# Products of a matrix of ones in front of TensorE's waits in a streaming encoder layer

### What is the reference?

```python
h = rmsnorm(x, norm_mix_g)
u = einsum('btd,dc->btc', h, w_in)            # 10 column groups
y_a = rglru(...); y_b = ssd(...); y_c = gated_delta(...); y_d = s5(...)
x = x + einsum('btc,cd->btd', concat(y_a, y_b, y_c, y_d), w_out)
x = x + cross_attend(rmsnorm(x, norm_cross_g), mem_k, mem_v, w_cq, w_co)   # 4 heads, 256 memory tokens
x = x + swiglu(rmsnorm(x, norm_ffn_g), w_gate, w_up, w_down)               # hidden 2816
y = rmsnorm(x, norm_final_g)
```

### What was edited?

Four places get products of the 128x128 matrix of ones with itself, in plain float32, into the bank that the section's own first product then overwrites. In `pe_columns` and `pe_stats` the wait for the bank now comes ahead of the other wait.

```diff
+        def pe_warm(eng, bank, times):
+            for _ in range(times):
+                eng.matmul(bank[:, 0:P], ones[:], ones[:], start=True, stop=True)
 
         def pe_columns(eng, i, s, n):
+            bank = pe_bank(eng, s.f)
+            if FIRST_OF_H[i] and s.kind in ("u", "w"):
+                pe_warm(eng, bank, 6)
+            elif s.p == 0 and s.kind in ("u", "k"):
+                pe_warm(eng, bank, 3)
             hi, lo = (v3(w, KD) for w in pe_weights(eng, s))
-            bank = pe_bank(eng, s.f)
...
                 bank = pe_bank(eng, s.f + j - js[0])
+                if s.kind == "s" and j == js[0] and (FIRST_OF_H[i] or s.p == 0):
+                    pe_warm(eng, bank, 4)
...
                 bank = pe_bank(eng, s.f + dd)
+                if dd == 0 and s.b == 0 and (s.kind == "vo" or s.a == len(BLOCKS) - 1):
+                    pe_warm(eng, bank, 6)
...
         def pe_stats(eng, s):
             n, cols_ = s.a, s.b
+            bank = pe_bank(eng, s.f)
+            if NS[s.ni][0] == "final":
+                pe_warm(eng, bank, 12 if NS[s.ni][1] in (0, NP - 2) else 0)
             eng.wait_ge(sq_used, SQ_COUNT[s.ni])
-            bank = pe_bank(eng, s.f)
```

### What does the profiler show before the change?

One profiled execution on the slowest core, in us unless ns is written; L12 is line 12 of the kernel. 1 busy time (PEld: TensorE's weight loads), 2 busy tenths in 40 slices (PEclk: granted clock), 3 DMA queues, 4 the chain that ended last, 5 costly groups with the idle time before them and its releaser, 6 DMA issues.

```text
span 3966.4 us, 67837 instructions
## 1 busy us (share of the span) xinstructions
PE 3585.8 (90%) x26310; PEld 3422.0 (86%) x26310; DVE 2192.2 (55%) x4725; ACT 1349.8 (34%) x2489; POOL 96.8 (2%) x319
## 2 busy tenths in 40 slices
PE   6779787888978999888999998999998999989998
PEld 6768786788878999888999988899988899989998
DVE  6556754358765666663655572655573555554323
ACT  5453434234534342422322332322332332322101
POOL 2200001000000000000000000000000000000000
PEclk9989897789989999999999999999999999999999
DMA  6767567657777677777566567566667465566776
GB/s 221 236 221 253 196 209 247 199 188 234 251 245 280 240 277 250 268 239 250 195 228 217 201 236 277 194 230 225 216 218 278 164 219 181 201 227 246 247 252 213
DMA packets 370432, 909.60 MB, mean 229 GB/s; under 512 B 34624, under 2 KB 173504, under 8 KB 369728
## 3 DMA queue, kind: packets, MB, share of 16 engines
q1 hardware_dynamic: 370112, 905.27, 66.5%
HBM read 730.56 MB, written 174.57 MB: 228 GB/s over the span
## 4 chain that ended last, share of the span: by engine, by line
PE 51%; issue 19%; DVE 12%; DMA 6%; ACT 5%; DVEq 3%; SPq 2%; POOLq 1%; ACTq 1%; POOL 0%; PEldq 0%; PEld 0%
PE banks L465 14%; PE banks L466 13%; PE banks L467 13%; PE banks L1623 2%; DVE wlo_sb L1127 2%; DMA wlo_sb<-kept_dram 2%; ACT whi_sb L935 1%; DMA kept_dram<-wlo_sb 1%; PE banks L883 1%; DMA ldb_sb<-y_dram 1%; DVE uc_sb L1219 1%; DVE m_p_sb L2230 1%; DVE m_p_sb L2200 1%; PE banks L1593 1%; DVE hl_sb L1146 1%
## 5 line engine op out<-in xcount | busy, mean ns | idle before, releaser
L465 PE MATMUL banks<-hh_sb,whi_sb 128*128 128x384 f32 (+1 forms) x3360 | 1157.4, 344 | 104.2 <-DVE wlo_sb L1127 29.7
L466 PE MATMUL banks<-hh_sb,wlo_sb 128*128 128x384 f32 (+1 forms) x3360 | 1122.0, 334 | 0.0
L467 PE MATMUL banks<-hl_sb,whi_sb 128*128 128x384 f32 (+1 forms) x3360 | 1120.6, 334 | 0.0
L465 PEld LDWEIGHTS banks<-hh_sb,whi_sb 128*128 128x128 f32 x3360 | 652.2, 194 | 134.8 <-DVE wlo_sb L1127 37.4
L466 PEld LDWEIGHTS banks<-hh_sb,wlo_sb 128*128 128x128 f32 x3360 | 653.5, 194 | 1.6 <-issue 0.5
L467 PEld LDWEIGHTS banks<-hl_sb,whi_sb 128*128 128x128 f32 x3360 | 651.5, 194 | 0.0
L465 PE MATMUL banks<-g_hi_sb,whi_sb 128*128 128x384 f32 (+2 forms) x1504 | 512.4, 341 | 57.5 <-DVE x_sb L1324 27.4
L466 PE MATMUL banks<-g_hi_sb,wlo_sb 128*128 128x384 f32 (+2 forms) x1504 | 497.6, 331 | 0.0
L467 PE MATMUL banks<-g_lo_sb,whi_sb 128*128 128x384 f32 (+2 forms) x1504 | 497.2, 331 | 0.0
L1324 DVE TENSOR_TENSOR x_sb<-x_sb,banks 128x384 f32<-128x384 f32 (+2 forms) x400 | 201.6, 514 | 281.7 <-PE banks L467 273.2
L465 PEld LDWEIGHTS banks<-g_hi_sb,whi_sb 128*128 128x128 f32 x1504 | 291.4, 194 | 73.0 <-DVE x_sb L1324 31.5
(11 more groups left out here) (442 smaller groups left out, 4916.9 us busy)
## 6 DMA issues: line engine op xcount, KB each, us to landing
whi_sb<-kept_dram SPq DMA_DIRECT2D x504, 512.0 KB, 3.9
wlo_sb<-kept_dram SPq DMA_DIRECT2D x504, 512.0 KB, 5.1
raw_sb<-w SPq DMA_DIRECT2D x176, 512.0 KB, 5.2
kept_dram<-whi_sb SPq DMA_DIRECT2D x112, 512.0 KB, 5.4
kept_dram<-wlo_sb SPq DMA_DIRECT2D x112, 512.0 KB, 6.4
uc_dram<-uc_sb SPq DMA_DIRECT2D x90, 192.0 KB, 2.7
ldb_sb<-x_t SPq DMA_DIRECT2D x64, 192.0 KB, 4.5
plain_sb<-w SPq DMA_DIRECT2D x32, 256.0 KB, 5.0
```

The source lines that it names most:

```text
L465: eng.matmul(out, xh, yh, start=first, stop=False)
L466: eng.matmul(out, xl, yh, start=False, stop=False)
L467: return eng.matmul(out, xh, yl, start=False, stop=last)
```

### How fast was the old version?

| what | value |
| --- | --- |
| median of three runs | 3968.19 us (3960.0 to 3970.13) |
| the profiled execution | 3968.14 us, its span 3966.4 us |
| TensorE products busy (PE) | 3585.8 us, 90% of the span, 26310 instructions |
| weight loads busy (PEld) | 3422.0 us |
| VectorE busy (DVE) | 2192.2 us, 55% |
| ScalarE busy (ACT) | 1349.8 us, 34% |
| granted TensorE clock, mean | 0.944 |
| chain that ended last | PE 51%, issue 19%, DVE 12%, DMA 6%, ACT 5% |

### What did the forecast say?

The prediction took TensorE to bound most of the kernel, with its clock behind waits as what the change can reach. Gains of 15 to 34 us less 10 to 20 us gave about 10 us faster: 3956 us, range 3930 to 3986.

### Did it help?

New time over old: 1.0052, so slower.

The kernel became slower: 3985.44 us (3975.41 to 3992.81, 6 runs) against 3969.01 us (3960.0 to 3973.6, 6 runs), a ratio of 1.0052 with an interval of 1.0035 to 1.0068. The forecast was 3956 us.

What follows compares the result with a forecast made beforehand.

Steps and rivals of the forecast that it cites:

- 15 to 34 us gained by a faster clock: Whole kernel: sets shorten idle gaps so TensorE's clock drops less, in the early stages and at waits behind 850 us.
- 10 to 20 us of added products on the path: Added products not falling into existing idle time, where awaited data is already there or comes in the middle of them.
- 40 to 90 us of added TensorE work: All added products together, most expected in idle time that exists anyway; a set of six covers 0.7 to 1.8 us.
- The count of 339: Number of added products, counted by the conditions of the diff, with nothing removed and no wait made shorter.
- The 18.6 us of waiting for g_lo: Behind 850 us, 7 waits; with 13.1 us in 7 for the normalised input, about 8 long enough to drop the clock.
- The price of one product: One plain float32 product estimated at 0.11 to 0.15 us at full clock, twice that at half.
- the early stages: Between 400 and 700 us, clock 0.85, TensorE busy 239 of 300 us: an estimated gain of 10 to 20 us.
- the later waits: Behind 850 us, waits for g_lo and the normalised input: gaps shortened rather than closed, gaining 5 to 14 us.
- the gap of 5.05 us: TensorE idle until g_lo arrives, clock back by about 1610.3: roughly 3.6 us at half pace, losing about 1.7 us.
- The other side: Data mostly there already, clock drops anyway after the sets, products on the path for 25 us: 3993 us; chance of slower 0.20.
- The step from an idle gap to products at half pace: Mechanism at the g_lo gap: last product before lasts 0.34 us, TensorE idles 5.05 us, products behind last 0.52 us.

### Why was the prediction wrong?

The forecast was 3956 us, a little faster than before: 15 to 34 us gained by a faster clock, less 10 to 20 us of added products on the path. Both terms failed. The products cost more than that at 18 places alone, and the gain did not appear.

**The main cause.** Of the 74 sets of products of ones, 18 sets of six stand in front of products that take gated rows (the first of each pair of `vo` sections, and the last block of `d`), and the rows are already there. At 15 of these places TensorE had been idle for at most 0.3 us before the change, so there was no idle time to fill, and each set delays everything behind it by about 1.36 us. Shown by the runs: with these sets left out and the others kept, the kernel took 3967.81 us (ratio to the kernel before 1.0007, interval 0.9996 to 1.0018); with these sets alone it took 3994.16 us (1.0062, 1.0041 to 1.0084); with twice as many products in them 4006.12 us (1.0097, 1.0076 to 1.0119).

**The products were counted as mostly hidden.** The prediction took 40 to 90 us of added TensorE work, of which 10 to 20 us would lie on the path, and 15 to 34 us of gain against it. The count of 339 was right, and 62.9 us of busy time lies in the range. The part on the path was mis-sized: these 18 sets alone cost 24.6 us by the ratio. It could have been read from the trace before: a sum of waits over a stretch says nothing of the place of a set. The 18.6 us of waiting for g_lo, the low part of the gated rows, had been taken as time that the sets would fill. But they fall mostly inside products and sections that get no set: the four gaps of 5.05, 4.01, 3.91 and 1.09 us (at 1607, 2227, 2838 and 3489 us) are 5.04, 3.99, 3.90 and 1.08 us after the change.

**The price of one product.** The prediction read four records of plain float32 products in 0.61 us as four products, and estimated 0.11 to 0.15 us for one. Here 339 products leave 678 records, so a product is two. With twelve products at one of the 18 places the set held TensorE for 2.70 us, with six for 1.36 us; the second six took 1.34 us, 0.22 us for each product at full clock, one and a half to two times the estimate. All 339 are about 75 us by that price, so it is partly luck that the total lay in the range, whose upper part was meant for products at half pace. By the Trainium skill, "FP8 and Floating Point Precision", section "TensorE Precision Notes", a true float32 product takes four passes through the array. The trace agrees roughly: products of the split operands with 384 columns follow each other every 0.177 us, so four passes of 128 columns would be an estimated 4 x 128 / 384 x 0.177 = 0.24 us, against 0.22 us measured.

**The gain was expected in time and showed only in the clock.** The prediction put 10 to 20 us on the early stages and 5 to 14 us on the later waits. With the 231 other products alone the kernel was 0.07% slower than before, within the noise, although the mean clock rose from 0.944 to 0.947. This is the larger of the two misses: even without the 18 costly sets nothing is gained, net of what the other products cost. In the first 300 us, where 111 of them stand, the clock rose from 0.89 to 0.91, but the work behind hardly came earlier. The row of 544 of the mixer's products, of the kernel after (count; shortest, median and longest ns; first and last start):

```profile
L1628 PE MATMUL banks<-m_p_sb,mixc_sb x544: 272/273/423, 307.7 to 3509.8; 128*32 128x128 f32 x182
```

The first of them starts at 307.7 us, in the kernel before at 309.8 us, and with the 231 products alone at 309.0 us. With the 18 sets alone, which add nothing before 668 us, it starts at 311.7 us, so single executions differ by as much. In that stretch TensorE still waits for split weights; that they pace it is argued from the waits, and no run took them away. The waits of TensorE in the first 300 us (us in total, times, longest), before and then after:

```profile
PE banks L465 <- DVE wlo_sb L1127: 30.2, 15, 7.7
PE banks L465 <- DVE hl_sb L1146: 19.5, 5, 11.0
```

```profile
PE banks L465 <- DVE hl_sb L1161: 16.9, 5, 7.5
PE banks L465 <- DVE wlo_sb L1142: 15.7, 9, 6.1
```

These waits became shorter by 17.1 us in sum, with products of ones in their place, and the work behind started hardly earlier.

**A faster clock also brings the next wait forward.** At the first section on a new input the blocks are awaited one after another, in the middle of the products. Timeline of TensorE (start, us, instruction, idle before it), before and then after:

```profile
2415.50 0.41 PE L465 MATMUL banks<-hh_sb,whi_sb 128*128 128x384 f32 x1 [2.00 <-DVE hl_sb L1144]
...
2421.56 0.69 PE L465 MATMUL banks<-hh_sb,whi_sb 128*128 128x384 f32 x1 [3.34 <-DVE hl_sb L1144]
```

```profile
2427.93 1.50 PE L727 MATMUL banks<-ones_sb 128*128 128x128 f32 x12
2430.09 0.41 PE L465 MATMUL banks<-hh_sb,whi_sb 128*128 128x384 f32 x1 [0.66 <-DVE hl_sb L1159]
...
2437.14 0.69 PE L465 MATMUL banks<-hh_sb,whi_sb 128*128 128x384 f32 x1 [5.24 <-DVE hl_sb L1159]
```

The set cuts the first wait from 2.00 to 0.66 us, the products behind it run at full pace, and TensorE then stands 5.24 us instead of 3.34 us at the next block, behind which it runs at half pace again. From the first product on the input to that block it is 6.06 us before and 7.05 us after. Of the 1.90 us of longer wait, 0.91 us is pace that turned into waiting. The other 0.99 us is a later block: ScalarE, which makes its high part, waited 5.80 us instead of 4.81 us for its load from device memory. Why the load came later is open. The rows of ScalarE, before and then after:

```profile
2420.40 1.52 ACT L974 ACTIVATE hh_sb<-ldb_sb 128x384 fp32r<-128x384 f32 x3 [4.81 <-DMA ldb_sb<-y_dram]
```

```profile
2435.98 1.55 ACT L989 ACTIVATE hh_sb<-ldb_sb 128x384 fp32r<-128x384 f32 x3 [5.80 <-DMA ldb_sb<-y_dram]
```

At 1804 us the same kind of set did win: 6.05 us between the same two products became 5.35 us, and the product behind the second wait took 0.44 us in place of 0.69 us. Over the 231 products outside the 18 sets such wins and the costs even out, as the ratio of 1.0007 says.

By the Trainium skill, "TensorE: Matmul & The Clock Gate", section "HAM oscillation — how this bites in real kernels", the penalty of a throttled stretch is its duration times one half. By that rule, 44 us less at half pace would give an estimated 22 us back. No run here tests the rule by itself, since none lowers the time at half pace without added products: the kernel took 16.4 us more, with the 24.6 us of the 18 sets in it, and with the 231 other products alone some 24 us less at half pace came with no gain, net of what these products cost. At the block at 2437 us, saved pace turned into waiting.

**Two small slips.** In the stretch behind the gap of 5.05 us, a clock of 0.97 over ten microseconds is 0.6 us at half pace, so the clock was back by 1610.6 us and not 1610.3 us. And about 10 us faster than 3968 us is 3958 us, not 3956 us. Neither decides anything.

**What held.** The other side was named with its mechanism, that the awaited data is mostly there already and the products lie on the path, with 25 us, which is what the 18 sets cost; but the clock, which it expected to drop anyway after the sets, was higher in the mean. It was given too small a chance. The step from an idle gap to products at half pace is in both traces.

### What carries over to other kernels?

Work that is to fill a wait has to be checked place by place: look in the timeline at the instruction that it would precede, and put it there only if the engine is idle right in front of it, for longer than the filler lasts. A sum of waits, or a mean clock, doesn't tell that. A higher granted clock should be worth time where TensorE itself, and not the arrival of its operands, sets the end; this is argued from the waits, and no run tested it alone. Price a filler by its own kind of data: here a plain float32 product of 128 columns costs more array time than one of the split operands with 384.

### What did the runs show of the hardware that had not been expected?

A plain float32 product of 128 columns shows up as two records, and holds the array for 0.22 us at full clock, while a product of split operands with 384 columns holds it for 0.177 us. Across the kernels the granted clock and the time rose together: 0.950 with 3985.44 us, 0.944 with 3969.01 us before. With the sets doubled at the 18 places the clock of the profiled execution was 0.951, at 4006.11 us, the highest clock and the longest time of all profiled executions. Within one kernel it is the other way round: of 17 executions of the kernel before, the fastest took 3957.37 us at 0.945 and the slowest 3977.38 us at 0.940. Whether the clock makes the time there, or longer waits make both, is open.
